# Value gathers of the second sample group: two per prompt item from item 13 on, in place of four every two items

## What was changed

In each step from 8 on, GpSimd now waits for a count of `sc_full` ahead of its first gather and again ahead of its third. The counts go up by one for every two gathers: 14 and 15 for step 8, 16 and 17 for step 9, and so on to 28 and 29 for step 15. The waits of steps 10 to 13 (17, 19, 21 and 23, each ahead of four gathers) are gone. Steps 8, 9, 14 and 15, which had waited for their buffers alone, now wait for `sc_full` too. The waits for the buffers stay, and so does the order of the gathers.

```diff
@@ -419,9 +419,9 @@
                     pool.wait_ge(psum_full, T_COL[2 * (s + 3) + 1] + 1)
                 elif s >= 6:
                     pool.wait_ge(v_used, {6: 1, 7: 2, 8: 7, 9: 8, 14: 9, 15: 10}.get(s, s - 7))
-                if 10 <= s < 14:
-                    pool.wait_ge(sc_full, 2 * s - 3)
                 for bb in range(4):
+                    if s >= 8 and bb % 2 == 0:
+                        pool.wait_ge(sc_full, 14 + 2 * (s - 8) + bb // 2)
                     pool.indirect_dma_start(
                         v_buf(v_slot(s))[:, bb, :], None, rows,
                         bass.IndirectOffsetOnAxis(ap=vidx[:, 0, 4 * s + bb:4 * s + bb + 1], axis=0))\
```

## The program it belongs to

```python
def _mla_attend_causal(q_lat, q_pe, ckv, kpe):          # prompt
    ...
        s = jnp.einsum('bqhr,bkr->bhqk', ql, ckv) + jnp.einsum('bqhp,bkp->bhqk', qp, kpe)
        ...
        pr = jax.nn.softmax(s, axis=-1).astype(ckv.dtype)
        return jnp.einsum('bhqk,bkr->bqhr', pr, ckv)

def _mla_attend_paged(q_lat, q_pe, ckv, kpe, pool_ckv, pool_kpe, page_table):   # samples
    past_c = pool_ckv[page_table]
    past_p = pool_kpe[page_table]
    ...
    s_past = (jnp.einsum('bthr,bnsr->bhtns', q_lat, past_c)
              + jnp.einsum('bthp,bnsp->bhtns', q_pe, past_p)).reshape(b, h, t, n_past)
    ...
    pr = jax.nn.softmax(s, axis=-1).astype(ckv.dtype)
    return (jnp.einsum('bhtns,bnsr->bthr', pr_past, past_c)
            + jnp.einsum('bhtk,bkr->bthr', pr[..., n_past:], ckv))
```

## The kernel as it stood

| | |
|---|---|
| median of three runs | 1534.14 us (1530.45 to 1539.41) |
| profiled execution | 1534.15 us, span 1532.3 us |
| mean granted TensorE clock of it | 0.984 |
| TensorE matmul busy | 1471.8 us (96%) |
| TensorE weight load busy | 1181.5 us (77%) |
| VectorE busy | 1047.7 us (68%) |
| ScalarE busy | 271.4 us (18%) |
| GpSimd busy | 131.5 us (9%) |

### One profiled run, no edit

One profiled execution on the slowest core, in us unless ns is written; L12 is line 12 of the kernel. 1 busy time (PEld: TensorE's weight loads), 2 busy tenths in 40 slices (PEclk: granted clock), 3 DMA queues, 4 the chain that ended last, 5 costly groups with the idle time before them and its releaser, 6 DMA issues.

```text
span 1532.3 us, 18942 instructions
## 1 busy us (share of the span) xinstructions
PE 1471.8 (96%) x7032; PEld 1181.5 (77%) x7032; DVE 1047.7 (68%) x2104; ACT 271.4 (18%) x575; POOL 131.5 (9%) x138
## 2 busy tenths in 40 slices
PE   7999989899999999999999899999999999999994
PEld 6887745488888888888877678788888888888783
DVE  3363266768876766766868776787766766767867
ACT  4000034312101001011233321121001011011232
POOL 0002223400000000000203001300000000000110
PEclk9999999999999999999999999999999999999997
DMA  8305677612222222222204111222222222222101
GB/s 324 108 25 163 192 213 219 235 56 83 83 83 83 83 83 83 83 83 97 83 28 169 50 61 56 86 83 83 83 83 83 81 82 80 80 82 94 68 29 58
DMA packets 39468, 152.35 MB, mean 99 GB/s; under 512 B 6673, under 2 KB 19378, under 8 KB 26706
## 3 DMA queue, kind: packets, MB, share of 16 engines
q1 hardware_dynamic: 34258, 134.37, 25.3%
q0 software_dynamic: 5120, 16.78, 3.7%
HBM read 148.11 MB, written 3.02 MB: 99 GB/s over the span
## 4 chain that ended last, share of the span: by engine, by line
PE 90%; DVE 5%; DMA 1%; issue 1%; POOL 1%; ACT 0%; SPq 0%; DVEq 0%; POOLq 0%; ACTq 0%
PE psum L530 71%; PE psum L500 12%; PE psum L643 1%; PE psum L485 1%; POOL ring L425 1%; PE psum L749 1%; DVE arena L1114 1%; DMA arena<-in_rows,vidx 1%; PE psum L678 1%; PE psum L770 1%; DMA arena<-in_keys 1%; PE psum L714 0%; PE psum L628 0%; POOL arena L425 0%; PE psum L811 0%
## 5 line engine op out<-in xcount | busy, mean ns | idle before, releaser
L530 PE MATMUL psum<-arena 128*128 128x272 f32 x2112 | 502.7, 394 | 0.0
L530 PEld LDWEIGHTS psum<-arena 128*128 128x128 f32 x2112 | 402.1, 191 | 82.9
L1114 DVE TENSOR_TENSOR arena<-psum,arena 128x272 f32<-128x272 f32 x584 | 257.8, 441 | 246.8 <-PE psum L530 222.3
L530 PE MATMUL psum<-B,ring 128*128 128x272 f32 x768 | 193.5, 394 | 8.1 <-ACT B L896 4.4
L530 PE MATMUL psum<-arena,ring 128*128 128x272 f32 x704 | 175.7, 392 | 0.0
L530 PEld LDWEIGHTS psum<-B,ring 128*128 128x128 f32 x768 | 145.2, 190 | 39.4 <-ACT B L896 4.9
L530 PE MATMUL psum<-A,ring 128*128 128x272 f32 x640 | 160.6, 393 | 1.6 <-DVE A L1519 1.5
L530 PEld LDWEIGHTS psum<-arena,ring 128*128 128x128 f32 x704 | 133.5, 190 | 27.3
L500 PE MATMUL psum<-A,ring 128*128 128x272 f32 x576 | 137.2, 400 | 8.0 <-ACT A L955 8.0
L530 PEld LDWEIGHTS psum<-A,ring 128*128 128x128 f32 x640 | 121.4, 190 | 27.3 <-DVE A L1519 2.0
L500 PEld LDWEIGHTS psum<-A,ring 128*128 128x128 f32 x576 | 110.9, 194 | 33.3 <-ACT A L955 8.0
(11 more groups left out here) (207 smaller groups left out, 1229.5 us busy)
## 6 DMA issues: line engine op xcount, KB each, us to landing
ring<-in_weights SPq DMA_DIRECT2D x98, 1024.0 KB, 4.7
arena<-in_keys SPq DMA_DIRECT2D x128, 144.0 KB, 3.1
arena<-in_attw SPq DMA_DIRECT2D x1, 3072.0 KB, 21.2
h<-in_xT SPq DMA_DIRECT2D x4, 544.0 KB, 7.1
out_yT<-A SPq DMA_DIRECT2D x8, 272.0 KB, 2.3
arena<-in_pemb SPq DMA_DIRECT2D x2, 544.0 KB, 5.7
ring<-in_weights SPq DMA_DIRECT2D x2, 512.0 KB, 6.2
arena<-in_bias SPq DMA_DIRECT2D x1, 640.0 KB, 8.5
```

Source lines behind the costliest of these rows:

```text
L530: end = pe.matmul(bank(g, n), lhs[:, c, :], x(c), start=c == 0, stop=c == 3)
L1114: ins = dve.tensor_tensor(out, bank(g, n), more, ALU.add)
```

## Forecast, written ahead of the run

It took GpSimd's row of gathers and the last one's landing as the bound: +1.3 us of later gathers, less up to 0.8 us absorbed, nothing behind the loop, giving 1535.2 us, range 1531 to 1539 us.

## Timing with the edit

About level: a run takes 0.26% more time than it did.

| | before | after |
|---|---|---|
| median | 1534.14 us (33 runs, 1530.13 to 1540.92) | 1538.62 us (33 runs, 1532.23 to 1542.84) |
| ratio | | 1.0026, 95% interval [1.0018, 1.0035] |
| profiled execution, span | 1534.15 us, 1532.3 us | 1538.19 us, 1536.3 us |
| mean granted TensorE clock | 0.984 | 0.980 |

The kernel is slower by about 4 us by the ratio (2.8 to 5.4 us by its interval), so it stays within half a per cent. Forecast were +1.1 us, to 1535.2 us.

The account below looks back on a forecast made before the run.

Parts of the forecast that it names:

- Bound by GpSimd's row of gathers and the last landing: Steps 8 to 15: gathers 1.25 us apart, then the last landing of 9.17 us, for which TensorE stands 2.09 us.
- Only the first new waits bind, and set the row back by 1.3 us: Steps 8 and 9: step 9's first gather 0.9 us later, its third another 0.4 us; later waits, to item 28, hidden.
- The landing absorbs part of the shift, up to 0.8 us: Last gather's landing, sharing transfer engines with weights that don't move: may take up to 0.8 us off the 1.3 us.
- the sum: Whole effect of the change in the loop: +1.3 us from the later gathers, less up to 0.8 us absorbed at the landing.
- Nothing behind the loop changes: After the loop: no change in time from the output projection on.
- The rival: a longer stand lowers the clock: TensorE's longer stand lowers its clock for a while and late buffers add; 8 us for both; chance of slower 0.04.
- Its bound of 1542.5 us: Whole kernel: the time even with 8 us for the lower TensorE clock and late buffers together.

## Review

### Why the prediction was right on the direction and the range, and short on the size

**The main cause.** The new waits start the gathers later, and the last gather then lands together with weight loads that fill the transfer engines: in the profiled executions it starts 1.72 us later but TensorE stands 4.85 us for it in place of 2.09, and the output projection begins 3.14 us later. That the loads are the other half of the cause is shown by taking them away. With three of the four weight loads held back until the last value products, the last gather started just as late, landed in 3.7 us instead of 10.0, and the changed kernel took 1534.86 us (ratio 0.9998 [0.9983, 1.0013] to the kernel before; beside the loads the change's ratio is 1.0026 [1.0018, 1.0035]). With the loads held back in both kernels the change set the projection back by 0.40 us, counted from the score product of item 14; beside the loads, by 3.37 us.

The time lies in the range, but the range was mostly the spread of the runs: the forecast was +1.1 us and about 4 us came. Point by point:

- *Bound by GpSimd's row of gathers and the last landing.* Right as to what the change would hit: it moved just that wait. As a bound it was too strong. With the second to fourth weight loads held back in the kernel before, the last gather landed in 4.5 instead of 9.2 us and the stand was gone, but the projection began only 0.6 us earlier and the time stayed (ratio 0.9997 [0.9984, 1.0011]). VectorE's softmax and a fall of TensorE's clock to 0.66 from 300 to 305 us stood right behind the gather. The 2.09 us of stand before the change were nearly free, and what the change added came on top of them in full.

- *Only the first new waits bind, and set the row back by 1.3 us.* Right in the main as to which waits bind, and its 1.3 us were met up to step 9 by luck. Step 8 started 1.08 us later (forecast 0.6) and step 9 1.30 us (forecast 0.9); the wait ahead of step 9's third gather, put at 0.4 us, didn't bind. The forecasts of 0.6 and 0.9 us fit a gather that starts as soon as the score product ends. In the changed kernel the score products of items 13 and 15 ended at 248.84 and 254.52 us and the gathers started at 249.62 and 255.31 us, some 0.8 us behind; each of these gathers has two waits ahead of it, where the one of step 8 started 0.30 us behind its single wait before the change. Another 0.42 us came up to the last gather, as four gathers took 1.10 to 1.17 us on GpSimd in place of 0.95 (before, one took 1.21); why, no run here tells. With the new waits of steps 8 and 9 alone the kernel took 1537.92 us (ratio 1.0025), the whole cost. The waits of steps 12 to 15 are hidden in the changed kernel, but not harmless: with them alone the kernel took 1537.77 us (ratio 1.0022), since with early gathers two of them bind in step 12 and delay the last gather by 1.04 us.

- *The landing absorbs part of the shift, up to 0.8 us.* This is the step that failed. Nothing was absorbed: the landing of the last gather grew from 9.17 to 10.03 us, and the value products began 2.59 us later than before where the sum had 0.5 to 1.3 us. The prediction took 9.17 us as a length that goes with the gather, or shrinks. In fact it depends on where the gather falls among the loads: before, the last gather landed with the third weight load (297.38 and 297.2 us), after, 2.9 us behind it (299.96 and 297.1 us) and 0.7 us ahead of the fourth, while the three gathers ahead of it landed 1.6 to 1.8 us later, as they had started. Why the last one alone took longer is not shown beyond this. The Trainium skill, page "DMA: Bandwidth & Descriptors", section "Queues, rings and completion order", says that each transfer engine goes round-robin between the queue rows it has work for, a packet at a time; by that rule a gather and the weight loads, which sit in different queues, share the engines for as long as both have work. The trace agrees so far: both queues move data in every microsecond from 290 to 297 us, and the last four gathers, issued 1.25 us apart, landed at 292.7, 294.7, 296.6 and 300.0 us, 1.9 to 3.3 us apart.

- *How the price grows with the delay.* Not in proportion. With 1.04 us of delay (the waits of steps 12 to 15 alone) and 1.08 us (one wait for the score of item 13, ahead of step 8) the last landing was 2.9 and 3.2 us later than before; with 1.95 us (the change) and 1.99 us (its waits of steps 8 and 9 alone) it was 2.8 and 2.4 us later; with 4.94 us (these waits for scores one item later) it was 5.5 us later, all counted from the score product of item 14 and in one trace each. So most of the price is due for the first microsecond. Where within that microsecond it begins wasn't tried. In the times the case of 1.08 us cost less than the others (ratio 1.0015 [1.0006, 1.0023], runs from 1533.99 to 1540.28 us), though its profiled execution has the full stand; that it pays the price in some executions only would fit, and is argued, not shown.

- *Nothing behind the loop changes.* Right by program. The profiled spans differ by 4.0 us, 3.14 us of them up to the projection. From the projection's first product to the last norm's it took 1211.24 us before and 1212.10 us after, and 1211.3 to 1212.5 us in the six other traces, with 1212.38 us in that of the kernel before with the loads held back; so the 0.86 us is within what these traces differ by and isn't put down to the change. The changed kernel's trace has more of TensorE's lower clock there: 0.80 in place of 0.86 over the 25 us from 843 us (840 before), 0.91 in place of 0.96 over the 40 us from 908 us (905 before).

- *The rival: a longer stand lowers the clock.* It was named with up to 8 us and came in part. From 300 to 305 us the granted clock was 0.53 instead of 0.91, mostly the lower of its two levels (1.2 and 2.4 GHz), and the way from the last value products to the projection took 8.86 instead of 8.31 us: 0.55 us. Its bound of 1542.5 us is not a clean sum: 8 us on 1534.14 us give 1542.1 us, on the forecast 1543.2 us.

Together: 2.59 us of later products and 0.55 us of slower clock, 3.14 us, against a forecast of 0.5 to 1.3 us. The measured 1538.62 us lies just inside the range of 1531 to 1539 us, near its upper end.

What this sum leaves open: it is from one execution of each kernel. Over the executions on record the time goes with TensorE's mean granted clock already in the kernel before: 8 of 52 had 0.980 or 0.981 and took 1538.9 us on average, 10 had 0.986 or more and took 1532.2 us. Of the changed kernel 24 of 35 had 0.980 or 0.981. So how much of the 4 us is a lower clock in an average execution isn't settled by the 0.55 us of this pair.

### What to carry to other kernels

A landing time read from a trace belongs to what was in flight beside it. When a change moves a transfer that ends on the path, look at what is issued around it (here four weight loads of 1 MB issued within 8.4 us) and ask behind which of them it will now finish; don't carry the length over. And a stand on the chain of waits is worth only as much as the next wait behind it allows: removing the 2.09 us gained nothing in the time here, adding 2.76 us cost all of it.

### What the runs showed of the hardware that was not expected

- The last gather, of 256 KB, landed in 3.7 and 4.5 us with three of the four weight loads held back, and in 9.2 to 11.3 us beside them; from 290 to 295 us the engines then moved 394 to 419 GB/s. The Trainium skill, page "DMA: Bandwidth & Descriptors", section "Where 436 GB/s comes from", gives 435 GB/s as the ceiling of the ports. The traces stay just under it in stretches of 5 us: 421 GB/s at most beside the gathers, 426 GB/s where the held-back loads run alone.
- The start of a gather 1 us later made its landing 3 us later (from 36.96 to 38.00 us, and from 46.1 to 49.1 us behind the score product of item 14), while another 0.9 us made it no later (38.91, and 48.9 us).
- A gather with two waits ahead of it started some 0.8 us behind the score product that ended the later wait (249.62 against 248.84 us, 255.31 against 254.52 us); with a single wait it started 0.28 us behind (252.42 against 252.14 us, step 8's third gather).
